# Four of the seven Strassen products of a feed-forward pair issued over 512 columns, with a new division of the adds

**Trace summary.** How to read it: one execution, slowest core, us unless ns; L and a number is a source line. 1 busy time by engine, 2 the same in 40 slices (tenths; PEclk the granted TensorE clock), 3 DMA queues, 4 the chain that set the end, 5 groups by cost and what they waited for, 6 DMA issues and landing times.

```text
span 2184.3 us, 35402 instructions
## 1 busy us (share of the span) xinstructions
PE 2161.4 (99%) x13640; PEld 1918.4 (88%) x13640; DVE 1334.5 (61%) x2315; ACT 1068.6 (49%) x1927; POOL 779.0 (36%) x573
## 2 busy tenths in 40 slices
PE   9999999999999999999999999999999999999998
PEld 8999998878888989898899999887778887989896
DVE  7656667464436928385766666657655346747475
ACT  4434345563435525254643534466654445535353
POOL 3201116567638030305420111555548555120203
PEclk9999999999999999999999999999999999999999
DMA  4323334213313333333232333320004312333332
GB/s 152 122 93 95 110 113 134 77 49 109 123 39 107 107 97 108 95 110 123 87 118 96 97 107 114 119 79 29 20 11 132 110 49 77 116 97 96 108 97 78
DMA packets 58199, 207.50 MB, mean 95 GB/s; under 512 B 6960, under 2 KB 7088, under 8 KB 57264
## 3 DMA queue, kind: packets, MB, share of 16 engines
q1 hardware_dynamic: 56016, 197.68, 28.9%
q10 hardware_dynamic: 2016, 7.55, 0.9%
HBM read 203.10 MB, written 2.10 MB: 94 GB/s over the span
## 4 chain that ended last, share of the span: by engine, by line
PE 93%; DVE 3%; ACT 1%; POOL 1%; issue 1%; DMA 0%; DVEq 0%; ACTq 0%
PE bank L1772 14%; PE bank L1773 14%; PE bank L1774 14%; PE bank L1983 11%; PE bank L1988 11%; PE bank L1985 11%; PE bank L2184 2%; PE bank L2145 2%; PE bank L2117 1%; PE bank L2118 1%; PE bank L1872 1%; PE bank L1874 1%; PE bank L1873 1%; PE bank L1791 1%; PE bank L1802 1%
## 5 line engine op out<-in xcount | busy, mean ns | idle before, releaser
L627 POOL TENSOR_TENSOR w_lo<-w_raw,w_hi 128x1024 fp32r<-128x1024 f32 (+1 forms) x226 | 530.1, 2354 | 1175.3 <-ACT w_hi L804 1175.2
L1772 PE MATMUL bank<-h_hi,w_hi 128*128 128x512 f32 x960 | 377.8, 394 | 1.5 <-DVE h_lo L1751 0.8
L1773 PE MATMUL bank<-h_lo,w_hi 128*128 128x512 f32 x960 | 374.4, 390 | 0.0
L1774 PE MATMUL bank<-h_hi,w_lo 128*128 128x512 f32 x960 | 373.8, 389 | 0.0
L804 ACT ACTIVATE w_hi<-w_raw 128x1024 fp32r<-128x1024 f32 (+1 forms) x227 | 230.4, 1021 | 130.5 <-PE bank L1774 92.4
L1772 PEld LDWEIGHTS bank<-h_hi,w_hi 128*128 128x128 f32 x960 | 180.3, 188 | 45.5 <-issue 3.3
L1774 PEld LDWEIGHTS bank<-h_hi,w_lo 128*128 128x128 f32 x960 | 180.2, 188 | 38.2
L1773 PEld LDWEIGHTS bank<-h_lo,w_hi 128*128 128x128 f32 x960 | 180.5, 188 | 34.2
L1983 PE MATMUL bank<-x_hi,w_hi 128*128 128x256 f32 x864 | 139.6, 284 | 0.3
L1772 PE MATMUL bank<-x_hi,w_hi 128*128 128x512 f32 x352 | 139.2, 396 | 0.0
L1988 PE MATMUL bank<-x_hi,w_lo 128*128 128x256 f32 x864 | 138.9, 283 | 0.0
(11 more groups left out here) (307 smaller groups left out, 5036.0 us busy)
## 6 DMA issues: line engine op xcount, KB each, us to landing
w_raw<-w_dram SPq DMA_DIRECT2D x315, 512.0 KB, 3.5
w_raw<-w_dram SPq DMA_DIRECT2D x64, 448.0 KB, 3.3
f<-mem_dram ACTq DMA_DIRECT2D x5, 1024.0 KB, 5.2
out_dram<-t SPq DMA_DIRECT2D x8, 256.0 KB, 2.2
t<-x_dram SPq DMA_DIRECT2D x2, 512.0 KB, 6.9
f<-cmp_w_dram ACTq DMA_DIRECT2D x1, 1024.0 KB, 4.9
t<-x_dram ACTq DMA_DIRECT2D x2, 256.0 KB, 5.5
t<-x_dram ACTq DMA_DIRECT2D x1, 512.0 KB, 8.1
```

The lines of the kernel that those rows point to most:

```text
L627: pool.tensor_tensor(w_lo[:, slot(s), 0:n * P], w_raw[:, s % RAW, 0:n * P], w_hi[:, slot(s), 0:n * P].bitcast(F32), ALU.subtract).then_inc ...
L1772: pe.matmul(dst, w_hi[:, slot(s), w], m_hi[:, k, :], start=k == 0, stop=False)
L1773: pe.matmul(dst, w_hi[:, slot(s), w], m_lo[:, k, :], start=False, stop=False)
L1774: last = pe.matmul(dst, w_lo[:, slot(s), w], m_hi[:, k, :], start=False, stop=k == n - 1)
```

**Old kernel.**

| what | value |
|---|---|
| median time of 3 runs | 2186.6 us |
| the profiled execution's span | 2184.3 us |
| TensorE matmul busy | 2161.4 us (99%), granted clock 1.00 in the windows looked at, that is 2.4 GHz |
| VectorE busy | 1334.5 us (61%) |
| ScalarE busy | 1068.6 us (49%) |
| GpSimd busy | 779.0 us (36%) |
| TensorE's waits for `keep1` (L895) and `keep3` (L903) | 1.7 us in 5 waits, 1.1 us in 4 |
| one VectorE add of 256 columns with a PSUM operand (L1497) | 424 ns mean |

**Task.**

```python
def swiglu(x, w_gate, w_up, w_down):     # 1024 -> 2816 -> 1024
    return (silu(x @ w_gate) * (x @ w_up)) @ w_down
for i in range(2):
    x = layer_norm(DN_ALPHA * x + 0.5 * swiglu(x, ffn1...), ...)
    ...
    x = layer_norm(DN_ALPHA * x + 0.5 * swiglu(x, ffn2...), ...)
```

**Patch.** Products 1, 6, 5 and 3 write both halves of their bank: the passes hi·hi and hi·lo of one weight chunk become one matmul over 512 columns (x's or the combination's hi in the left half, its lo in the right), and lo·hi stays at 256 columns, in the left half. ScalarE now copies the right half, and VectorE adds the left half to it (`join1`, `join2`, `join3`, `join_last`); TensorE's next product in that bank waits for the join. The second gate half is joined before its silu (`right_last`, `join_last`, `silu_second`), where silu read PSUM before. In all groups but the first of a part GpSimd takes over `up_rest`, a subtraction of 512 columns. The orders of ScalarE and VectorE inside the loop are changed. `x_hi` and `x_lo` become halves of one tile. Some semaphores of the start are merged.

```diff
+            def quarter_joint(g, w, i, both, begin, rest, done):
+                hi, lo = w
+                a = bank_a(g)[:].rearrange("p (h s) -> p h s", h=2)
+                columns = [slice(512 * i + P * k, 512 * i + P * k + P) for k in range(4)]
+                for k, c in enumerate(columns):
+                    pe.matmul(a, hi[:, c], both[:, :, k, :], start=begin and k == 0, stop=False, skip_group_check=True)
+                pe.wait_ge(*rest)
+                for k, c in enumerate(columns):
+                    last = pe.matmul(a[:, 0, :], lo[:, c], both[:, 0, k, :], start=False, stop=k == 3, skip_group_check=True)
+                last.then_inc(done, 1)
...
                 def prod5(g):
-                    pe.wait_ge(snap2, g.count + 1)
+                    pe.wait_ge(joined2, g.count + 1)
-                    quarter(bank_a(g)[:, 0:256], w_pair(g, 1), 0, comb[1], False, (late_lo, g.count + 1), m5)
+                    quarter_joint(g, w_pair(g, 1), 0, x[:, :, 0:4, half[1]], False, (late_lo, g.count + 1), m5)
...
                 def prod6(g):
-                    pe.wait_ge(snap1, g.count + 1)
+                    pe.wait_ge(joined1, g.count + 1)
...
ScalarE
                 def keep2(g):
                     act.wait_ge(m6, g.count + 1)
-                    act.activation(snaps(g, 1), bank_a(g)[:, 0:256], ACT.Copy).then_inc(snap2, 1)
+                    act.activation(snaps(g, 1), bank_a(g)[:, 256:512], ACT.Copy).then_inc(snap2, 1)
...
GpSimd
                 for part in range(len(FPARTS)):
+                    for g in st.groups[part][1:]:
+                        up_rest(g)
                     feed(st.out[part][-1])
...
VectorE
-                def sums_first(g):
+                def sums_first(g, joins=None):
...
                     dve.tensor_tensor(wsum[:, 1024:1536], raw_half(g.up, 0), raw_half(g.up, 1), ALU.add).then_inc(wsum_ready, 1)
+                    if joins:
+                        join1(joins)
                     landed(dve, g.gate)
...
+                def join2(g):
+                    dve.wait_ge(snap2, g.count + 1)
+                    dve.tensor_tensor(snaps(g, 1), snaps(g, 1), bank_a(g)[:, 0:256], ALU.add).then_inc(joined2, 1)
...
                 whole(2)
                 late_rest(begin)
                 lo(2, 0)
+                join1(begin)
                 first(begin)
...
                     for g in mine:
-                        if before:
-                            up2(before)
+                        early = g.i == 1 or not g.next
+                        if early:
+                            join1(g)
                         if g.i == 1:
                             first(g)
                         if g.next:
-                            sums_first(g.next)
+                            sums_first(g.next, None if early or g is begin else g)
                         if g.i != 1 and g is not begin:
                             first(g)
                         if g.next:
                             sums_second(g.next)
+                        if before:
+                            join_last(before)
+                        if g.next:
                             if g is not begin:
                                 gate_rest(g.next)
+                        join2(g)
+                        if g.next:
                             pair_rest(g.next)
-                        if before:
-                            up1(before)
                         if g.next:
                             late_rest(g.next)
                         if before:
+                            up1(before)
+                        join3(g)
+                        up2(g)
+                        if before:
                             lo(before.pair, before.first)
-                        if g.next:
-                            up_rest(g.next)
                         before = g
```

More of the change, by code:

```diff
@@ L310, in build @@
         t = sb("t", [P, KC, SEQ])
-        x_hi = sb("x_hi", [P, KC, SEQ], F32R)
-        x_lo = sb("x_lo", [P, KC, SEQ], F32R)
+        x = sb("x", [P, 2, KC, SEQ], F32R)
+        x_hi, x_lo = x[:, 0], x[:, 1]
         with nc.sbuf_tensor("ta", [P, KC, SEQ], F32) as ta:
@@ L374, in build @@
                 4: (t4[0], t4[1])}
+        rows_joint = ra[:, 0:2048].rearrange("p (h k s) -> p h k s", h=2, k=4)
         lng = sb("lng", [P, NLN, KC])
@@ L411, in build @@
         pool_set = sem("pool_set")
-        iota_done = sem("iota_done")
         dist_f = sem("dist_f")
@@ L418, in build @@
         cmp_in = sem("cmp_in")
-        sinks_neg = sem("sinks_neg")
         out_done = sem("out_done")
@@ L457, in build @@
         snap1, snap2, snap3 = [sem(f"snap{i}") for i in range(1, 4)]
-        first_out, up2_out, up1_out = sem("first_out"), sem("up2_out"), sem("up1_out")
+        first_out, last_right, last_out, up_out = sem("first_out"), sem("last_right"), sem("last_out"), sem("up_out")
+        joined1, joined2, joined3 = sem("joined1"), sem("joined2"), sem("joined3")
         diff_ready, comb_hi, comb_lo = sem("diff_ready"), sem("comb_hi"), sem("comb_lo")
@@ L634, in _ @@
             pool.memset(eps[:], EPS).then_inc(pool_set, 1)
-            pool.iota(dist_i[:, 0:512], [[1, 512]], base=-384, channel_multiplier=-1).then_inc(iota_done, 1)
+            pool.iota(dist_i[:, 0:512], [[1, 512]], base=-384, channel_multiplier=-1).then_inc(pool_set, 1)
             pool.iota(dist_i[:, 512:640].rearrange("p (i n) -> p i n", i=NT), [[-128, NT], [16, 32]], base=0,
-                      channel_multiplier=-1).then_inc(iota_done, 1)
-            pool.iota(dist_i[:, 640:896], [[1, 256]], base=-128, channel_multiplier=-1).then_inc(iota_done, 1)
-            pool.wait_ge(pool_set, 5)
+                      channel_multiplier=-1).then_inc(pool_set, 1)
+            pool.iota(dist_i[:, 640:896], [[1, 256]], base=-128, channel_multiplier=-1).then_inc(pool_set, 1)
+            pool.wait_ge(pool_set, 8)
             pool.affine_select(out=ident[:], in_=ident[:], compare_op=ALU.not_equal, fill=1.0, base=0,
@@ L655, in masks @@
                 pool.wait_ge(consts_in, 64)
-                pool.tensor_scalar(nsinks[:], sinks[:], -1.0, None, ALU.mult).then_inc(sinks_neg, 1)
+                pool.tensor_scalar(nsinks[:], sinks[:], -1.0, None, ALU.mult).then_inc(dist_ready, 1)
             def base(st, j):
@@ L660, in base, with up_rest @@
                                    ALU.add).then_inc(base_in, 1)
+            def up_rest(g):
+                hi, rest = w_up(g)
+                pool.wait_ge(up_hi, g.count + 1)
+                pool.wait_ge(late_lo, g.count + 1)
+                pool.tensor_tensor(rest, raw_half(g.up, 1), hi.bitcast(F32), ALU.subtract).then_inc(up_lo, 1)
             def ffn(st):
@@ L710, in mixer @@
                     pool.wait_ge(x_ready, KC * (st.ln + 1))
-                    pool.wait_ge(sinks_neg, 1)
+                    pool.wait_ge(dist_ready, 6)
                     for p in range(2):
@@ L894, in keep1 @@
                     act.wait_ge(m1, g.count + 1)
-                    act.activation(snaps(g, 0), bank_a(g)[:, 0:256], ACT.Copy).then_inc(snap1, 1)
+                    act.activation(snaps(g, 0), bank_a(g)[:, 256:512], ACT.Copy).then_inc(snap1, 1)
                 def keep2(g):
                     act.wait_ge(m6, g.count + 1)
-                    act.activation(snaps(g, 1), bank_a(g)[:, 0:256], ACT.Copy).then_inc(snap2, 1)
+                    act.activation(snaps(g, 1), bank_a(g)[:, 256:512], ACT.Copy).then_inc(snap2, 1)
                 def keep3(g):
                     act.wait_ge(m5, g.count + 1)
-                    act.activation(snaps(g, 2), bank_a(g)[:, 0:256], ACT.Copy).then_inc(snap3, 1)
+                    act.activation(snaps(g, 2), bank_a(g)[:, 256:512], ACT.Copy).then_inc(snap3, 1)
                 def silu_first(g):
@@ L908, in silu_first, with right_last, silu_second @@
                     act.activation(own, own, ACT.Silu)
-                def silu_second(g):
+                def right_last(g):
                     act.wait_ge(m3, g.count + 1)
                     act.wait_ge(z["hidden"], st.p0 + g.pair - 1)
-                    act.activation(gated[g.pair % 2][:, half[1]], bank_a(g)[:, 0:256], ACT.Silu).then_inc(z["gated"], 1)
+                    act.activation(gated[g.pair % 2][:, half[1]], bank_a(g)[:, 256:512], ACT.Copy).then_inc(last_right, 1)
+                def silu_second(g):
+                    act.wait_ge(last_out, g.count + 1)
+                    own = gated[g.pair % 2][:, half[1]]
+                    act.activation(own, own, ACT.Silu).then_inc(z["gated"], 1)
                 begin = st.groups[0][0]
@@ L936, in ffn @@
                     for g in mine:
-                        if before and before is not begin:
-                            keep3(before)
                         if g is not begin:
@@ L942, in ffn @@
                             gate_round(g.next)
-                        if before:
-                            silu_second(before)
```

(64 more changed lines are left out.)

**Effect.** Slower: a run takes 0.58% more time than it did.

| | before | after |
|---|---|---|
| median time | 2186.6 us | 2198.1 us (2197.0 to 2201.7) |
| profiled execution's span | 2184.3 us | 2195.2 us |
| matmuls | 13640 | 12424 |
| TensorE matmul busy | 2161.4 us | 2153.3 us |
| VectorE busy | 1334.5 us | 1402.9 us |

The change made the kernel slower: the ratio is 1.0058, 95% interval 1.0047 to 1.0070, and the medians lie 11.5 us apart.

What follows compares the result with a forecast made beforehand. TensorE was taken to bound the groups' loop, so its pitch and any new wait count. 2186.6 - 12.2 + 14.4 + 5.6 - 2.8 = 2191.6 us, range 2183 to 2201.

Steps and rivals of the forecast that it cites:

- The gain from longer matmuls: In the groups, four 512-column matmuls replace eight of 256, 0.96 to 0.92 us; 304 times 0.04, 12.2 us gained.
- The loop stays with TensorE: In the steady loop, VectorE's 8.80 us become about 9.8, just under TensorE's 9.92 for a group.
- The later parts' starts: In each later part's first group, product 5's join stands behind the gate's remainder: 0.7 us, eight times, 5.6 us lost.
- The blocks' starts: In each block's first group, product 5 waits for `join2` behind four weight sums: 3.6 us idle, four times, 14.4 us.
- the old waits: TensorE's waits for `keep1` and `keep3` in the kernel before, absorbed by the later start: 2.8 us taken off.
- slower as the likeliest outcome: Whole kernel: slower by over 0.2% had chance 0.48, within 0.2% 0.36, faster by over 0.2% 0.16.

**Why the prediction was right on the direction and low on the loss.**

**The main cause.** The change makes TensorE's next product wait for an add on VectorE, and at the starts of the four feed-forward blocks VectorE is behind. Product 5 of a block's first group waited 3.1 to 3.2 us for its join, which stood behind the next pair's four weight sums. With the joins left out the kernel took 2178.4 us, with them 2198.1: they cost 19.7 us and turn a gain of 8.2 us into a loss. In the kernel before, with no join in it, that one wait put in alone cost 16.4 us; some 7 us of its price were TensorE's clock, which fell behind the wait in all four blocks. By the lengths of the groups' stretches (from the first to the last matmul of the products in each of the twelve parts) the joins cost 12.0 us in the four first parts (+13.6 against +1.6 us without them) and 6.4 us in the eight later ones (0.80 each).

**The gain from longer matmuls: right.** Predicted were 304 joint products at 0.04 us, 12.2 us, and a group of 9.92 us. In the loop a group took 9.93 us, and with no wait left in them the later parts were 1.04 us shorter for 28 joint products, 0.037 us each, 11.3 us if all 304 gave it.

**The loop stays with TensorE: right, by a narrow margin.** VectorE's work for a group was put at about 9.8 us for 9.92 of TensorE. In a window of 10 us it was busy for 9.90, and TensorE for 10.00. With one subtraction of 512 columns more on VectorE a group took 10.31 us and the kernel 2217.9 us. Handing that subtraction to GpSimd is what keeps the loop with TensorE.

**The later parts' starts: right.** 0.7 us each, 5.6 us in all, were predicted. The wait and the slow matmuls behind it cost 0.79 us each (1.04 of gain shrunk to 0.25), 6.3 us. With that join and ScalarE's copy moved forward the kernel took 2193.9 us and these parts kept their gain.

**The blocks' starts: the step that was mis-sized, 11.6 us for 16.6.** The prediction took 3.6 us of idle TensorE in each, 14.4 us, and then 2.8 us off, as the later start would absorb the old waits: 11.6 us net. The measured loss is 13.6 us of longer first parts and 3.0 us of gain eaten by it, 16.6 us. The wait at product 5 was sized well: 3.1 to 3.2 us of idle time, from start to start 3.3 to 3.4 and 13.2 us in all. That the old waits go was right too: with the wait alone in the kernel before, none for ScalarE's copies was left. What failed is that product 5 was taken for the only new wait there. The waits of three other products were put at nothing:

- Product 6 of a block's first group waits for its own join, 0.24 us in the first block and 0.6 us in the others, 2.1 us in all.
- In three of the blocks product 3 came 0.35 us late and product 2 of a later group 0.3 us, 2.0 us in all. They wait for VectorE, which the stall holds back through ScalarE: ScalarE copies product 5's sum before it rounds the next weights, and VectorE stood idle for 1.84 us for that rounding.

Without any join the first parts still had waits of 0.3 to 0.5 us for ScalarE's copies and for the gate-up product, 4.9 us in all, so a part of these small waits came with the rest of the change and not with the joins. The matmuls behind each wait also start slowly, 1.00 us for four instead of 0.93.

**The clock: not in the prediction.** In the third block of the changed kernel TensorE came back from the wait, and about 1.2 us later, at 1095 us, its clock fell to half. Its rows and windows:

```profile
1093.83 1.17 PE L2041 MATMUL bank<-x,mv 128*128 128x512 f32 x4 [3.12 <-issue]
1094.83 0.91 PE L2044 MATMUL bank<-x,mv 128*128 128x256 f32 x4
1095.54 1.91 PE L2041 MATMUL bank<-x,w_hi 128*128 128x512 f32 x4
1097.25 1.05 PE L2044 MATMUL bank<-x,w_lo 128*128 128x256 f32 x4
```
```profile
1092.00:1095.00 3.00, 1.17 (x6) 1.02 (x7) 2.90 (x5) 1.06 (x1) 0.00 (x0) 1.00 0.65 210
1095.00:1098.00 3.00, 3.00 (x12) 2.61 (x12) 0.88 (x2) 2.15 (x4) 0.00 (x0) 0.50 0.36 135
1098.00:1101.00 3.00, 3.00 (x22) 2.83 (x22) 2.53 (x7) 1.45 (x2) 1.29 (x1) 0.93 0.07 14
```

Four 512-column matmuls took 1.71 us instead of 0.93, and this first part is 0.7 to 1.0 us longer than the other three. The Trainium skill ("TensorE: Matmul & The Clock Gate", section "Part 1: The HAM clock gate") says that an idle TensorE is gated to 1.2 GHz and returns to 2.4 GHz after sustained work, and that the timing varies from run to run. By that rule the trace agrees: a clock of 0.50 in the groups only behind such a wait, and in one of four of them here but in all four where the wait stood alone in the kernel before. It explains the prediction's miss in part only, as this profile has one such stretch in the groups. The other runs have no trace; their mean granted clock was 0.994 to 0.997, with the slowest run (2201.7 us) at 0.994, so some may have had more such stretches, which isn't shown.

**Is it one misplaced join?** No. With it moved ahead of the sums the kernel took 2192.6 us, not 2185; the wait went on to product 3, 1.8 us. With that join moved as well it took 2191.9 us, and the time was spread over four waits of 0.3 to 0.6 us. The two moves took the first parts' extra length from 13.6 to 9.2 and then 7.2 us. At a block's start VectorE is behind by more than one join: an order of its work chooses which product waits and can shorten the loss, but neither of the two orders tried ended it. What stays open is how much of the last 5 us another division of that work among the engines would give back, and what the moves at the blocks' and at the later parts' starts give together: no run shows either.

**Range and chances.** 2191.6 us was predicted, 2183 to 2201, with slower as the likeliest outcome; 2198.1 us is inside, 6.5 us above the centre. The slowdown of 11.5 us is more than twice the 5.0 us that the centre stood for, so the range held by its width. By the stretches, 5.0 us of the miss are the blocks' starts (16.6 against 11.6), 0.7 the later starts, 0.9 the smaller gain.

**What to carry to other kernels.**

A change that saves matmul time by putting another engine's operation between two dependent products should be priced where that engine is behind, at the starts of stages, and not in the steady loop. Walk the in-order queue of that engine there and ask for each waiting product in turn when its release comes: if the backlog is the limit, moving one operation forward hands much of the wait to the next product. Every product that gets such a release can wait, not only the one with the longest wait. Old waits may well vanish in a new one ahead of them, as they did here, but the stall also holds up the engines that later products wait for. A stall of some 2 to 4 us may cost the clock on top.

**What the runs showed of the hardware.**

- After idle stretches of 1.8 to 3.7 us TensorE sometimes, not always, ran at the lower clock: 0.85 us for four 256-column matmuls instead of 0.48, about 1.5 us lost in most of these stretches. In the groups it fell behind four of four such waits with the wait alone in the kernel before, one of four in the changed kernel, and two of four with one join moved. The same 1.79 us of idle was followed by the full clock in one block and by half clock in the next.
- The same 512 columns cost 0.24 us in two matmuls of 256 and about 0.23 us in one, counted from start to start in the loop (four took 0.93 us): the joined form saves about 0.01 us each.
- GpSimd can hold VectorE up. In the kernel without joins, GpSimd's subtraction and a VectorE add of two SBUF operands overlapped, and the add took 1.42 us instead of 0.68; an add with a PSUM operand under the same subtraction kept its 0.41 us:

```profile
54.45 1.29 POOL L666 TENSOR_TENSOR w_lo<-w_raw,w_hi 128x512 fp32r<-128x512 f32 x1 [22.20 <-DVE w_lo L1493]
54.54 0.41 DVE L1504 TENSOR_TENSOR f<-mkf,bank 128x256 f32<-128x256 f32 x1
54.88 1.42 DVE L1466 TENSOR_TENSOR f<-w_raw 128x512 f32<-128x512 f32 x1
56.22 0.68 DVE L1470 TENSOR_TENSOR f<-w_raw 128x512 f32<-128x512 f32 x1
```

The Trainium skill ("SBUF — State Buffer", section "Who interferes with whom") says that these two engines share one pair of SBUF ports under an exclusive lock. By that rule the trace agrees: the add ends 0.56 us after GpSimd's end at 55.74. In the changed kernel itself the same add was never slower than 0.69 us, as GpSimd's subtraction waits for the last remainder and so falls on VectorE's adds from PSUM.
